# Unread products of the identity in TensorE's order, ahead of the first block and ahead of the feed-forward part

## The edit

A helper issues `n` products of the 128x128 identity with itself into the PSUM bank `pD`, which nothing reads before it is written anew. It is called with 28 ahead of the wait for x, with 18 behind the first two turns of x, with 44 ahead of the wait for the last block before the feed-forward part, and with 18 behind the first two turns of that part.

```diff
+            def keep_busy(n):
+                for _ in range(n):
+                    pe.matmul(pD[:, 0:P], ident, ident, start=True, stop=True, skip_group_check=True)
+
             def product(u0, slot0, bank, hi, lo, units, chunk0=0, after=None, chunks=None, n=NBLK,
                         turning=None, turned=None,
-                        turning_next=None, by_tile=0, ahead=0, next_turns=BU, out=None):
+                        turning_next=None, by_tile=0, ahead=0, next_turns=BU, out=None, busy=0):
...
                     for g in range(ahead, 2):
                         turn(*turning, g)
+                    keep_busy(busy)
...
             pe.transpose(pC[:, 96:112], gain0[:, :], ident[0:16, 0:16]).then_inc(S("n_vecT"), 1)
+            keep_busy(28)
             for rt in range(RT):
                 pe.wait_ge(S(f"x_in{rt}"), 16)
...
                     product(BU * B, 0, B % 2, a_hi, a_lo, BU, after=after,
-                            turning=("x", x_sb, 0) if B == 0 else None)
+                            turning=("x", x_sb, 0) if B == 0 else None, busy=18)
...
                 if isinstance(b, int) and b == 0:
+                    keep_busy(44)
                     pe.wait_ge(evac_dve, 20)
                     for g in range(2):
                         turn("x2", y, 0, g)
+                    keep_busy(18)
```

## The program it belongs to

```python
def hybrid_layer(x, norm_g, w_in, ...):
    hn = rmsnorm(x, norm_g)
    proj = jnp.einsum('bsd,dc->bsc', hn, w_in)          # three attentions and their gates
    ...
    return x + jnp.einsum('bsd,de->bse', merged, w_out)

def trunk_layer(x, ctx, ...):
    h = rmsnorm_2(x, g_norm1) * (1 + sc1) + sh1
    ...                                                  # GLA and mLSTM scans, both directions
    x = x + gt1 * merge_groups(...)
    h2 = rmsnorm_2(x, g_norm2) * (1 + sc2) + sh2
    x = x + gt2 * conv_ffn(h2, rows, GRID_W, w_up, conv_w, conv_b, w_down)
```

## The kernel as it stood

| | before |
|---|---|
| time, median of 3 runs | 2119.81 us (2117.95 to 2119.86) |
| profiled execution: its time, its span | 2116.43 us, 2114.6 us |
| TensorE products busy | 2065.7 us, 98% of the span, 10093 of them |
| TensorE weight loads busy | 1721.6 us, 81% |
| VectorE busy | 1641.3 us, 78% |
| ScalarE busy | 1033.2 us, 49% |
| chain that ended last | TensorE 51%, VectorE 2%, DMA 1% of the span |
| granted TensorE clock, 12 to 16 us and over the whole span | 1.00, 0.996 |

### Its profile

How to read it: one execution, slowest core, us unless ns; L and a number is a source line. 1 busy time by engine, 2 the same in 40 slices (tenths; PEclk the granted TensorE clock), 3 DMA queues, 4 the chain that set the end, 5 groups by cost and what they waited for, 6 DMA issues and landing times.

```text
span 2114.6 us, 27254 instructions
## 1 busy us (share of the span) xinstructions
PE 2065.7 (98%) x10093; PEld 1721.6 (81%) x10093; DVE 1641.3 (78%) x2460; ACT 1033.2 (49%) x1289; POOL 118.6 (6%) x181
## 2 busy tenths in 40 slices
PE   7999999999999999999999999999999999999998
PEld 6787778888887878887888888788888888878886
DVE  5889998868787787787666776578999999875554
ACT  4454445654444545446335554455545555544443
POOL 0010001110001100011000000000000000100000
PEclk9999999999999999999999999999999999999999
DMA  8998779987877999896444347567778777767664
GB/s 312 309 308 261 255 233 345 334 251 243 268 248 235 360 320 339 317 324 194 140 130 116 110 130 250 169 202 234 233 228 251 241 228 223 210 218 233 192 193 139
DMA packets 286877, 503.57 MB, mean 238 GB/s; under 512 B 22906, under 2 KB 114496, under 8 KB 284720
## 3 DMA queue, kind: packets, MB, share of 16 engines
q1 hardware_dynamic: 276320, 468.77, 67.8%
q0 software_dynamic: 10448, 33.39, 5.6%
HBM read 488.40 MB, written 21.82 MB: 241 GB/s over the span
## 4 chain that ended last, share of the span: by engine, by line
PE 51%; DVE 2%; DMA 1%; ACT 0%; issue 0%; ACTq 0%; DVEq 0%
PE gemm_ps L2062 23%; PE gemm_ps L2582 8%; PE ps L2582 7%; PE gemm_ps L2585 4%; PE ps L2585 4%; PE ps L2435 1%; PE ps L2504 1%; DMA w_raw<-in_w_out_dram 1%; DVE w_lo L1218 1%; PE ps L2458 0%; PE ps L2457 0%; PE ps L2418 0%; PE ps L2399 0%; PE ps L2130 0%; PE ps L2380 0%
## 5 line engine op out<-in xcount | busy, mean ns | idle before, releaser
L1218 DVE TENSOR_TENSOR w_lo<-w_raw,w_hi 128x1024 fp32r<-128x1024 f32 (+1 forms) x688 | 830.3, 1215 | 328.9 <-ACT w_hi L785 325.6
L785 ACT ACTIVATE w_hi<-w_raw 128x1024 fp32r<-128x1024 f32 (+1 forms) x688 | 716.5, 1053 | 615.4 <-PE gemm_ps L2062 241.5
L2062 PE MATMUL gemm_ps<-w_hi,a_both 128*128 128x512 f32 x2944 | 950.0, 396 | 12.6 <-DVE w_lo L1218 6.6
L2062 PEld LDWEIGHTS gemm_ps<-w_hi,a_both 128*128 128x128 f32 x2944 | 553.8, 188 | 140.3 <-issue 9.7
L2062 PE MATMUL gemm_ps<-w_lo,a_both 128*128 128x512 f32 x1472 | 574.4, 390 | 0.0
L2062 PEld LDWEIGHTS gemm_ps<-w_lo,a_both 128*128 128x128 f32 x1472 | 277.4, 188 | 54.9 <-issue 1.0
L2582 PE MATMUL gemm_ps<-a_both,w_hi 128*128 128x512 f32 x704 | 194.5, 398 | 1.7 <-DVE a_both L1258 1.6
L2582 PE MATMUL ps<-a_both,w_hi 128*128 128x512 f32 x672 | 184.7, 394 | 0.0
L1967 DVE SCALAR_TENSOR_TENSOR acc<-gp,cw,acc 128x256 f32<-128x256 f32 x344 | 151.6, 481 | 7.7 <-ACT acc L1167 3.7
L2062 PE MATMUL gemm_ps<-w_hi,ft_hi 128*128 128x512 f32 x344 | 134.1, 390 | 3.2 <-DVE w_lo L1218 3.2
L2582 PEld LDWEIGHTS gemm_ps<-a_both,w_hi 128*128 128x128 f32 x704 | 121.3, 190 | 18.6 <-DVE a_both L1258 2.3
(11 more groups left out here) (443 smaller groups left out, 1855.4 us busy)
## 6 DMA issues: line engine op xcount, KB each, us to landing
w_raw<-in_w_in_dram SPq DMA_DIRECT2D x336, 512.0 KB, 4.8
w_raw<-in_w_up_dram SPq DMA_DIRECT2D x336, 256.0 KB, 3.4
mraw<-in_w_mod_dram SPq DMA_DIRECT2D x160, 512.0 KB, 6.5
w_raw<-in_w_down_dram SPq DMA_DIRECT2D x84, 512.0 KB, 4.4
w_raw<-in_w_out_dram SPq DMA_DIRECT2D x64, 512.0 KB, 5.4
mraw_ffn<-in_w_mod_dram SPq DMA_DIRECT2D x32, 512.0 KB, 4.9
w_raw<-in_w_up_dram SPq DMA_DIRECT2D x24, 512.0 KB, 5.1
fold_d<-msum POOLq DMA_DIRECT2D x8, 512.0 KB, 6.0
```

The costliest lines, as they stand in the source:

```text
L785: act.activation(w_hi[:, slot, :, 0:n], raw[:, slot, :, 0:n], ACT.Copy).then_inc(hi_done, 1)
L1218: dve.tensor_tensor(w_lo[:, slot, :, 0:n], raw[:, slot, :, 0:n], w_hi[:, slot, :, 0:n].bitcast(F32), ALU.subtract).then_inc(lo_done, 1)
L2062: mm = pe.matmul(out[:, rt, 0:n], x[:, chunk0 + k, rt * P:(rt + 1) * P], w[:, slot, kk, 0:n], start=(k == 0 and part == 0), stop=(k == chu ...
```

## Measured

The edit hardly moved the run time (+0.2%).

With the change the kernel takes 2122.52 us (median of 19 runs, 2120.41 to 2126.34) against 2118.74 us before (19 runs, 2115.76 to 2123.69): a ratio of 1.002, 95% interval 1.0013 to 1.0027. It is slower, by about 4 us (2.8 to 5.7 by the interval).

A forecast was written before the change was run, and what follows sets the result against it. It took TensorE, busy 98% of the span, to set the end. Feed-forward place 2.4 us slower, start 0.3 slower, filler overhead about 1: 3.7 us slower, so 2123.5 us, range 2116 to 2127.

The forecast's parts named there:

- What bounds the kernel: Whole kernel: TensorE, busy 98% of the span, sets the end, so early gains or losses stay unless another engine takes them back.
- What the idle time costs: First units behind TensorE's idle stretches: at its later pace they would save 2.2 us ahead of feed-forward, 2.1 at the start.
- What a filler costs: All 108 fillers: each plain f32 product of 128x128 tiles taken as 0.21 us, above the transposes' 0.11.
- The sum of the feed-forward place: Ahead of the feed-forward part: 4.6 us lost to 44 and 18 fillers, 2.2 won back, 2.4 us slower.
- extra 1 us: Both places: some overhead for each of the 108 fillers adds about 1 us in all.
- The sum of the start: Start of the kernel: 28 and 18 fillers hold the first product to about 15.9; 2.4 lost, 2.1 won, 0.3 us slower.
- The whole sum: Whole kernel: both places and the overhead make it 3.7 us slower, inside 0.2%; chance of within 0.2% 0.48.
- The other side: Both places: fillers cost 0.11 us, fit the idle time, 4 us won, about 2116 us; faster by over 0.2% 0.16.

## Review

### Why the prediction was right

The main cause: a filler, that is an unread product of two 128x128 f32 tiles, costs TensorE 0.223 us, and at that price the fillers run on past the moment when the input they were to bridge is there. TensorE takes its instructions in order, so the work behind them waits. The overrun is larger than what a TensorE kept at its quick pace wins back in the first unit of twelve products behind each idle stretch (2.9 us in place of 5): 3.0 us net ahead of the feed-forward part, 0.8 us at the start, 3.8 us in all, against a measured difference of 3.8 us (2122.52 against 2118.74). With half the fillers, so that they end in time, the kernel took 2113.76 us against 2119.08 for the kernel before; with as many fillers that take half the time each (transposes) it took 2113.71 us. Hence it is the time that they take that loses, not their presence, nor how many of them the program issues.

- **What bounds the kernel.** The prediction held that TensorE sets the end, so a delay early on is kept. It is: 731.04 us from the transposes behind the feed-forward part's first unit to the end before, 731.17 after.
- **What the idle time costs.** The prediction put the time that the slow first units lose at 2.2 us ahead of the feed-forward part and 2.1 us at the start, from the starts of units. With the fillers these units take 2.88 us in place of 5.09 (2.21 won) and 2.83 in place of 4.90 (2.07 won). In the kernel before, the granted clock shows the slow one (TensorE's columns: stretch, its length, busy time, clock, DMA share, GB/s):

```profile
1364.00:1368.00 4.00, 4.00 (x19) 1.00 0.02 7
1368.00:1372.00 4.00, 1.20 (x6) 1.00 0.00 0
1372.00:1376.00 4.00, 1.10 (x6) 0.63 0.97 386
1376.00:1380.00 4.00, 2.38 (x8) 0.50 1.00 300
1380.00:1384.00 4.00, 4.00 (x19) 0.59 0.73 232
1384.00:1388.00 4.00, 4.00 (x26) 1.00 0.12 19
```

  TensorE stood idle from 1369.2 to 1374.90, the clock fell to its lower level (0.50 of 2.4 GHz is 1.2 GHz), and it is back at 1.00 in the row from 1384, with TensorE busy without a break since 1378.47. After the change the same view reads 1.00 from 1371 to 1395. The Trainium skill, "TensorE: Matmul & The Clock Gate", Part 1, says that the lower level is the default and that activity releases it; the traces agree, with units of 5.09 us at 0.50 and 0.59 and of 2.88 us at 1.00.
- **What a filler costs.** This decided the sign. The prediction did not take the transposes' 0.11 us for it, but read from the chain of waits that the 64 score products of the same shape held at least 0.5% of the span, so at least 0.165 us each, and took 0.21. Measured are 0.223: 44 in 9.82 us. The timeline of the kernel before has a nearer row than that share: four of the score products stand from 1249.75 to the next product at 1250.56, 0.20 us each. In the Trainium skill, "FP8 and Floating Point Precision", section "TensorE Precision Notes", true FP32 makes four passes through the array; the trace agrees in so far as these 128 columns take 0.223 us where a product of 512 columns in fp32r follows the next after 0.23.
- **The sum of the feed-forward place.** It had the first unit begin 4.6 us later and run 2.2 us quicker, 2.4 slower in all, with an extra 1 us over all fillers of both places for overhead. Measured: the first unit begins 14.87 us after the last product of the part ahead in place of 9.66, 5.2 lost, 2.2 won, 3.0 slower. The missing 0.6 us is about what 62 fillers at 0.223 us last longer than at 0.21 (0.8 us), less the 0.2 us by which they began ahead of the modelled end of the last product.
- **The sum of the start.** It had 0.3 us slower, with the first unit at about 15.9; it begins at 16.41, and ends 0.83 us late. The gain of 2.1 us was right; the difference is again the price of the fillers, at both paces.
- **The whole sum, and luck.** The two places came to 2.4 + 0.3 = 2.7 us in the prediction and to 3.8 in the traces; both were too small, by the price of the fillers. The extra 1 us for overhead, for which no row stood, filled just this gap and made it 3.7. No overhead beside that price shows in the traces. So the sign and the mechanism were read rightly, but that the sum meets the measured 3.8 to a tenth is luck.
- **The other side** that it named, about 2116 us if fillers were as short as transposes, 4 us won, is what the experiment with transposes gave: 2113.71 us, 4.5 us faster by the ratio 0.9979.

### What to carry to other kernels

Keeping TensorE at work through an idle stretch of 6 us was worth 2.6 us ahead of the feed-forward part and 1.4 us at the start here, but only with fillers that end before the input comes: one that runs on delays everything behind it, as TensorE works in order. Take the price of a filler from a row of the same operation and type in the trace (a plain f32 product of 128x128 took twice a transpose of the same size), and choose the count so that TensorE still shows a short wait behind the fillers, as the 0.80 and 1.19 us of the kernel with half the fillers. The pauses that are left there (0.80 to 1.28 us) did not bring the slow pace back.

### What was not expected of the hardware

- **A short idle time sometimes costs the clock, too.** In unchanged code at 793 us TensorE waits for VectorE (L1614). In the profiled execution of the change it sat idle 2.56 us there, and the granted clock fell; before, it sat idle 2.2 us, and it did not. First the stretch after the change, then before (columns: stretch, length, busy times of PE, PEld, DVE, ACT and POOL, clock, DMA share, GB/s):

```profile
793.00:797.00 4.00, 1.44 (x8) 0.97 (x6) 3.45 (x4) 3.80 (x5) 0.75 (x1) 0.88 1.05 413
797.00:801.00 4.00, 4.00 (x11) 3.23 (x11) 3.00 (x4) 0.53 (x1) 0.76 (x1) 0.50 1.05 401
801.00:805.00 4.00, 4.00 (x15) 3.15 (x15) 1.12 (x1) 2.29 (x2) 0.62 (x1) 0.77 0.93 351
```

```profile
793.00:797.00 4.00, 2.84 (x14) 2.43 (x15) 3.92 (x5) 2.22 (x4) 0.09 (x1) 1.00 1.04 399
797.00:801.00 4.00, 4.00 (x19) 3.31 (x18) 2.98 (x4) 3.26 (x5) 0.76 (x1) 1.00 1.05 410
801.00:805.00 4.00, 4.00 (x20) 3.30 (x19) 3.48 (x4) 1.80 (x2) 0.76 (x1) 1.00 1.05 395
```

  From 797 to 805 TensorE made 26 products in place of 39. At the 0.23 us in which they follow each other the 13 missing are 3.0 us, an estimate: about half of the 5.8 us by which the two profiled executions differ between the two places of the change. In the kernel with the feed-forward fillers alone TensorE sat idle 2.41 us at this wait, and the clock stayed at 1.00.

  The length of the idle time alone does not decide it. Near 1870 us TensorE sits idle 2.38 to 2.39 us for VectorE in all five kernels; behind it the clock fell after the change, with transposes as fillers and with the feed-forward fillers alone, and stayed at 1.00 before and with half the fillers. What else decides is open. By the end this fall costs little: from the transposes behind the feed-forward part's first unit to the end it is 731.17, 731.39 and 731.25 us where it fell, 731.04 and 731.03 where it did not.

  One fall has no idle time ahead of it: between 940 and 960 us the mean granted clock is 0.91 after the change and 1.00 before (0.09 of 20 us is 1.8 us), and what TensorE did just ahead of the slow products, from 949.65 to 952.35, was 24 products of four columns each, which the kernel before makes as well. So one profile of each kernel cannot be compared by its span; the local stretches and the medians can. Among the 27 runs of the kernel before, which spread over 8 us, the longer ones have the lower mean granted clock (median 2121.3 us for the seven at 0.993, 2116.9 us for the five at 0.996); that falls of this kind make the spread is not shown, as these runs left no rows.
- **The granted clock does not show every slow stretch.** At the start of the kernel before it reads 1.00 from 12 to 20 us, while the products follow each other after 0.43 us until 17.9 (13.51 to 18.41 for twelve) and after 0.23 us from then on. There the starts of instructions tell the pace, not the column.
